# Separate programs for the core with the first part of a sequence and the core with its last part

## The diff under test

The build makes two plans. A head core has no F stream and 18 M supertiles; its part 1 comes from a new function, part1_alone. A tail core has 18 F supertiles and 14 M supertiles, with a distance (LAG) of 6 steps between the streams instead of 2: steps 0 to 5 have F work alone, steps 6 to 17 have both. Every engine branches once, at its start, on the core's number. The flag is gone. On a head core g, u and the other small products rotate over four banks (psG and the idle psX) until the first convolution; on a tail core every second convolution product of the steps with F alone goes to psO. A head core loads wg, wv and wu before wx. The rest (names n to nf or nm, tiles halo, sel5 and totS placed elsewhere) follows from that.

```diff
-LAG = 2
-def GATE_AT(n):
-    return min(LAG + 1, n)
+FULL = 32
+def roles(split):
+    return [(0, split, 2, 0), (split, FULL - split, 2 * split - FULL + 2, 256 * split)]
+ROLES = roles(18)
...
-def make_plan(n):
+def make_plan(nf, nm, LAG):
...
     def part1(k):
         m = k - LAG
-        if m >= n - 1:
+        if m >= nm - 1:
             return last_of_part1()
         f, fp, fn = k, k - 1, k + 1
         conv = f_ok(f)
-        first = k == n
-        second = LAG > 2 and k == n + 1
-        g = n if first else n + 1 if second else f
-        cv = conv or first or second
+        first = k == nm - 2 + LAG
+        g = nf if first else f
+        cv = conv or first

         def ct(i, value=0):
-            t = {1: 4, 3: 5}.get(i) if second else i
-            return t if value else cv and t is not None
+            return i if value else cv

         scan = f_ok(fp)
...
-        add(k == n - 1, "hl", 0)
-        add(LAG > 2 and first, "hl", 1)
+            add(k == LAG + 2 + w, "wl", w)
+        add(k == nm - 3 + LAG, "hl", 0)
+    def part1_alone(k):
+        m = k - LAG
+        if m >= nm - 1:
+            return last_of_part1()
+        if m < 0:
+            for w in range(4):
+                add(True, "ws", k, w)
+            return None
+        first = m == nm - 2
+        def conv(t, *what):
+            for w in what:
+                add(first, w, nf, t)
+        def tile(t):
+            add(True, "g", m, t)
+            add(True, "ge", m, t)
+            if t == 2:
+                conv(5, "sl")
+            conv(t, "xb", "xa")
+            add(True, "u", m, t)
+            add(True, "ue", m, t)
+            conv(t, "tp", "sl")
+        add(True, "sq", "M", m + 1)
+        add(True, "rv", "M", m + 1)
+        add(True, "v", m, 0)
+        add(True, "vs", m, 0)
+        add(m > 0, "mx", m - 1, 1)
+        add(m > 0, "me", m - 1, 1)
+        tile(0)
+        add(True, "xs", "M", m + 1)
+        add(True, "vn", m, 0)
+        tile(1)
+        add(True, "tr", "M", m + 1, 0)
+        add(True, "ev", "M", m + 1, 0)
+        conv(4, "xb", "xa")
+        add(True, "v", m, 1)
+        conv(4, "tp", "sl")
+        add(True, "tr", "M", m + 1, 1)
+        add(True, "ev", "M", m + 1, 1)
+        add(True, "dt", k)
+        add(True, "dq", k)
+        add(True, "vs", m, 1)
+        add(True, "dp", k)
+        conv(5, "xb", "xa", "tp")
+        tile(2)
+        add(True, "vn", m, 1)
+        add(True, "cu", k)
+        add(True, "ce", k)
+        tile(3)
+        add(k == LAG + 1, "gt", 0)
+        add(True, "mx", m, 0)
+        add(True, "me", m, 0)
+        for w in range(6):
+            add(k == LAG + 2 + w, "wl", w)
+        add(k == nm - 3 + LAG, "hl", 0)

...
+    S = "F" if nf else "M"
+    for step in (("sq", S, 0), ("rv", S, 0), ("xs", S, 0), ("tr", S, 0, 0), ("ev", S, 0, 0), ("tr", S, 0, 1), ("ev", S, 0, 1)):
+        add(True, *step)
+    if nf:
+        for k in range(nm + LAG):
+            part1(k)
+    else:
+        for k in range(nm + LAG):
+            part1_alone(k)
...
-def build(nf, nm):
-    assert nf == nm
-    n = nf
+def build():
     nc = bass.Bass("TRN2", target_bir_lowering=False)
-    NT = n * 256
+    NMAX = max(nm for _, nm, _, _ in ROLES)
...
-    xp = din("xp", [NT, D])
-    xc = din("xc", [NT, D])
+    xq = din("xq", [256 * FULL, D])
...
-        psGb = [psG[0][:].bitcast(BF16), psG[1][:].bitcast(BF16)]
+        psG += psX
+        psXO = {"X": [psX[0][:], psX[1][:]], "O": [psO[:, 0:512], psO[:, 512:1024]]}
+        psGb = [bank[:].bitcast(BF16) for bank in psG]
...
+        def role(nf, nm, LAG, base):
+            plan = make_plan(nf, nm, LAG)
+            N = {k: Count(plan, k) for k in sorted({p[0] for p in plan})}
+            g_use, g_cnt, q_use, q_n, o_use, o_n = {}, [0, 0, 0, 0], {}, 0, {}, 0
+            turn, nbanks = 0, 2 if nf else 4
+            x_bank, x_before, o_behind_x, x_last, o_last = {}, {}, {}, {"X": 0, "O": 0}, ("o", 0)
+            for p in plan:
+                kind = p[0]
+                if kind == "xb":
+                    if nbanks == 4:
+                        nbanks, turn = 2, turn % 2
+                    at = "O" if p[1] < min(nf, LAG) and p[2] % 2 else "X"
+                    x_bank[p] = at
+                    x_before[p] = ("x", x_last[at]) if at == "X" else o_last
+                    x_last[at] = N["xb"][p]
+                    if at == "O":
+                        o_last = ("x", N["xb"][p])
+                if kind in ("g", "u", "tr", "dt", "cu", "tf", "tx", "tb", "cb", "z"):
+                    banks = [turn]
+                    keys = [p]
+                elif kind == "sg":
+                    banks, keys = [turn, 1 - turn], [p + (0,), p + (1,)]
+                else:
+                    banks, keys = [], []
+                for b_, key in zip(banks, keys):
+                    g_cnt[b_] += 1
+                    g_use[key] = (b_, g_cnt[b_])
+                    turn = (b_ + 1) % nbanks
+                if kind in ("mx", "ms", "mz") or (kind == "ym" and p[3] == 0):
+                    q_n += 4 if p == ("ms", nm, 0) else 1
+                    q_use[p[:3]] = q_n
+                if kind in ("v", "gt", "gg") or (kind == "ws" and p[2] in (1, 2)) or (kind == "o" and p[3] == 0):
+                    o_n += 2 if kind == "gg" else 1
+                    o_use[p if kind != "o" else p[:3]] = o_n
+                    if o_last[0] == "x":
+                        o_behind_x[o_n] = o_last[1]
+                    o_last = ("o", o_n)
...
+                def load_x_proj():
+                    e.dma_start(out=wx[:, :, 0:512], in_=w_in_v[:, :, C_XBC:C_XBC + 512]).then_inc(d_wx[0], 16)
+                    if nf:
+                        e.wait_ge(ada_mm, 6)
+                    e.dma_start(out=wx[:, :, 512:1024], in_=w_in_v[:, :, C_XBC + 512:C_XBC + 1024]).then_inc(d_wx[1], 16)
+                    e.dma_start(out=wx[:, :, 1024:1552], in_=w_in_v[:, :, C_XBC + 1024:C_DT + 16]).then_inc(d_wx[2], 16)
+                def load_weights():
+                    e.wait_ge(ada_mm, 4)
+                    if nf:
+                        load_x_proj()
+                    for w_, c_, d_ in ((wg, C_G, d_wg), (wv, C_V, d_wv), (wu, C_U, d_wu)):
+                        for hf in range(2):
+                            e.dma_start(out=w_[:, :, hf * 512:(hf + 1) * 512], in_=w_in_v[:, :, c_ + hf * 512:c_ + (hf + 1) * 512]
+                                        ).then_inc(d_, 16)
+                    if not nf:
+                        load_x_proj()
...
+                        bank = psXO[x_bank[step]]
+                        for c in range(2):
+                            by, n_ = x_before[step]
+                            if by == "x" and n_:
+                                e.wait_ge(taps, 6 * n_ - 1 + c)
+                            elif by == "o" and n_:
+                                e.wait_ge(o_free, n_)
+                            if m == 1 and not nf:
+                                e.wait_ge(g_free[2 + c], g_cnt[2 + c])
+                            for kc in range(8):
+                                dst = bank[c][:, 0:259]
+                                if g == nf + nm:
+                                    dst = bank[c][:, 0:140].rearrange("p (s l) -> p s l", l=35)[:, :, 3:35]
+                                r = e.matmul(dst, lhsT=wx[:, kc, (2 * t + c) * 128:(2 * t + c + 1) * 128],
+                                             rhs=hT[g % 2][:, kc, 4:132] if g == nf + nm else hT[g % 2][:, kc, 1:260],
+                                             start=(kc == 0), stop=(kc == 7))
+                            r.then_inc(x_full, 1)
...
+        head, tail = (role(*r) for r in ROLES)
+        def by_core(which):
+            def program(e):
+                with e.If(e.partition_id() % 2 == 0):
+                    head[which](e)
+                with e.Else():
+                    tail[which](e)
+            return program

         block = st.enter_context(nc.Block())
-        block.tensor(pe_prog)
-        block.scalar(act_prog)
-        block.vector(dve_prog)
-        block.gpsimd(pool_prog)
-        block.sync(sp_prog)
+        block.tensor(by_core(0))
+        block.scalar(by_core(1))
+        block.vector(by_core(2))
+        block.gpsimd(by_core(3))
+        block.sync(by_core(4))
...
-        m["xp"] = x_prompt[s, 0:half]
-        m["xc"] = x_prompt[s, hb * half:(hb + 1) * half]
+        m["xq"] = x_prompt[s]
...
```

More of the change, by code:

```diff
@@ L37, in __getitem__ @@
         return self.at[step]
-def make_plan(n):
+def make_plan(nf, nm, LAG):
     plan = []
     def f_ok(s):
-        return 0 <= s < n
+        return 0 <= s < nf
     def m_ok(s):
-        return 0 <= s <= n
+        return 0 <= s <= nm
     def add(ok, *step):
@@ L64, in part1 @@
         conv = f_ok(f)
-        first = k == n
-        second = LAG > 2 and k == n + 1
-        g = n if first else n + 1 if second else f
-        cv = conv or first or second
+        first = k == nm - 2 + LAG
```

(178 more changed lines are left out.)

2093 lines of the change are left out of this document (1037 added, 1056 removed).

## The program it belongs to

```python
h = rms_norm(x, g_pre) * (1 + scale) + shift
z, xbc, dt_raw, u, v, gt = split(h @ w_in)              # 1024, 1536, 16, 1024, 1024, 1024 columns
xbc, conv_new = causal_conv(xbc, conv_prev, conv_w, conv_b)   # width 4, then silu
y, ssm_new = ssd_scan(xs, softplus(dt_raw + dt_bias), a, bm, cm, ssm_prev)   # a state goes from chunk to chunk
ssd_out = (y + d_skip * xs) * silu(z)
gmlp_out = silu(gt) * u * (W_s @ layer_norm(v) + b)     # 128-row chunks, no state
mix = concat(ssd_out, gmlp_out) @ w_out
out = x + gate * rms_norm(mix, g_post)
```

## Where the time went without the edit

| | before |
|---|---|
| median of 3 runs | 1578.1 us (1577.95 to 1578.9) |
| profiled execution, span of the slowest core | 1580.8 us |
| spans of the 8 cores | 1569.7 to 1580.8 us |
| PE (TensorE) busy | 1426.9 us, 90% |
| DVE (VectorE) busy | 1017.2 us, 64% |
| ACT (ScalarE) busy | 861.0 us, 54% |
| POOL (GpSimd) busy | 630.9 us, 40% |

### Its profile

The page is one execution under the profiler, slowest core; times in us unless marked ns, Lnnn a source line. Parts: engine busy times, 40 slices in busy tenths (PEclk is TensorE's granted clock), DMA queues, the critical chain, the costliest instruction groups (busy, mean ns, idle before and its releaser), DMA issues.

```text
span 1580.8 us, 34423 instructions; the slowest of 8 cores (1569.7 to 1580.8 us)
## 1 busy us (share of the span) xinstructions
PE 1426.9 (90%) x11958; PEld 1006.6 (64%) x11958; DVE 1017.2 (64%) x2076; ACT 861.0 (54%) x1489; POOL 630.9 (40%) x478
## 2 busy tenths in 40 slices
PE   5677999999999999998877999999999999999775
PEld 2455767777777777776664666666666666666532
DVE  0256757777777777775644666776766667767532
ACT  1245546666656556654533666566666665666531
POOL 0201212222222222222214566666666666666363
PEclk9668999999999999999987999999999999999887
DMA  8995112333343122212225122112221122222012
GB/s 248 195 183 170 67 62 80 101 103 107 108 108 93 71 80 81 81 54 68 67 68 141 68 81 81 67 69 81 81 80 54 69 81 81 81 81 74 28 63 107
DMA packets 75735, 144.82 MB, mean 92 GB/s; under 512 B 9613, under 2 KB 46487, under 8 KB 75567
## 3 DMA queue, kind: packets, MB, share of 16 engines
q1 hardware_dynamic: 55599, 104.31, 19.6%
q0 software_dynamic: 19968, 38.31, 11.1%
HBM read 121.02 MB, written 38.39 MB: 101 GB/s over the span
## 4 chain that ended last, share of the span: by engine, by line
PE 62%; DVE 14%; issue 8%; ACT 7%; POOL 5%; DMA 3%; SPq 0%; DVEq 0%; ACTq 0%; POOLq 0%
PE psX L959 15%; PE psO L1155 15%; PE psG L923 12%; DVE acc L1488 6%; PE psO L982 5%; POOL EW L860 3%; DVE tmpo L1700 3%; ACT EW L1388 2%; DMA wx<-w_in 2%; PE psG L1028 2%; PE psG L1120 2%; ACT L1287 1%; POOL small L875 1%; ACT acc L1259 1%; DVE xs L1419 1%
## 5 line engine op out<-in xcount | busy, mean ns | idle before, releaser
L1488 DVE SCALAR_TENSOR_TENSOR acc<-psX,smallc,acc 128x256 f32<-128x256 f32 (+1 forms) x1092 | 443.4, 472 | 79.9 <-ACT acc L1259 79.9
L959 PE MATMUL psX<-hT,wx 128*128 128x259 bf16 (+1 forms) x2912 | 371.3, 283 | 54.6 <-DVE acc L1488 47.7
L959 PEld LDWEIGHTS psX<-hT,wx 128*128 128x128 bf16 x2912 | 285.1, 101 | 128.6 <-issue 66.8
L1259 ACT ACTIVATE acc<-psX,smallc 128x256 f32<-128x256 f32 (+1 forms) x364 | 198.6, 558 | 221.5 <-PE psX L959 219.9
L860 POOL TENSOR_TENSOR EW<-EW,mCBT 128x1024 bf16<-128x1024 bf16 x66 | 139.6, 2126 | 205.4 <-ACT EW L1388 205.4
L755 POOL TENSOR_TENSOR small<-small,smallc 128x2 f32<-128x2 f32 (+1 forms) x33 | 23.0, 697 | 346.4 <-DVE small L1429 346.4
L923 PE MATMUL psG<-hM,wu 128*128 128x256 bf16 (+1 forms) x1088 | 126.7, 270 | 11.2 <-ACT sgt L1335 6.4
L923 PE MATMUL psG<-hM,wg 128*128 128x256 bf16 (+1 forms) x1088 | 127.2, 271 | 9.7 <-DVE bufC L1533 7.7
L1155 PE MATMUL psO<-wout,gC 128*128 128x512 bf16 x528 | 130.5, 392 | 4.2 <-DVE tmpo L1700 4.2
L923 PE MATMUL psG<-hT,wz 128*128 128x256 bf16 (+1 forms) x1088 | 128.3, 272 | 1.4 <-ACT bufB L1346 1.1
L1281 ACT ACTIVATE bufA<-acc 128x512 bf16<-128x512 f32 (+1 forms) x132 | 81.9, 621 | 84.0 <-DVE acc L1488 83.5
(11 more groups left out here) (183 smaller groups left out, 2255.0 us busy)
## 6 DMA issues: line engine op xcount, KB each, us to landing
xin<-xp SPq DMA_DIRECT2D x32, 512.0 KB, 4.4
xin<-xc SPq DMA_DIRECT2D x32, 512.0 KB, 4.3
res<-xc SPq DMA_DIRECT2D x32, 512.0 KB, 4.5
yc<-res POOLq DMA_DIRECT2D x32, 512.0 KB, 3.9
ada<-w_ada SPq DMA_DIRECT2D x8, 1024.0 KB, 10.4
ht_scr<-hM SPq DMA_DIRECT2D x16, 512.0 KB, 2.8
gc_scr<-bufC SPq DMA_DIRECT2D x16, 512.0 KB, 2.7
hT<-ht_scr SPq DMA_DIRECT2D x16, 512.0 KB, 4.0
```

The costliest lines, as they stand in the source:

```text
L959: r = e.matmul(dst, lhsT=wx[:, kc, (2 * t + c) * 128:(2 * t + c + 1) * 128], rhs=hT[g % 2][:, kc, 4:132] if g == 2 * n else hT[g % 2][:, k ...
L1259: e.activation(out=dst, in_=src, func=AF.Identity, scale=cw[:, i, 3:4], bias=cb[:, i:i + 1]).then_inc(acc_full, 1)
L1488: op = e.scalar_tensor_tensor(out=dst, in0=src, scalar=cw[:, i, k:k + 1], in1=dst, op0=ALU.mult, op1=ALU.add)
```

## On the chip

New time over old: 0.9651, so faster.

| | before | after |
|---|---|---|
| median of 4 runs each | 1578.03 us | 1522.91 us (1521.41 to 1527.29) |
| ratio to before | | 0.9651, interval 0.9633 to 0.9669 |
| profiled execution, span of the slowest core | 1580.8 us | 1522.3 us |
| spans of the tail cores | 1570.4 to 1580.8 us | 1516.6 to 1522.3 us |
| spans of the head cores | 1569.7 to 1577.8 us | 1482.6 to 1486.6 us |

In a few executions the cores of one die show a lower granted clock (0.80 to 0.92) and end 5 to 13% later; all medians count these executions, all ratios leave them out.

A forecast was written before the change was run, and what follows sets the result against it. PE was taken to bound both parts. For the tail core, which sets the end, +96, -84 and -84 us sum to -72, about 1506 us; predicted 1505 us, range 1485 to 1535 us.

The forecast's parts named there:

- Four more steps with F alone: Part 1, tail core: gains four steps without M work, 24 us each with waits, +96 us.
- The 5 us added for waits: Tail core, step with F alone: VectorE work near 19 us, TensorE about 14 us at full clock; with waits 24 us.
- Two steps with both streams less: Part 1, tail core: loses two steps holding F and M work, about 42 us each, -84 us.
- Part 2 gives 84 us: Part 2, tail core: two supertiles fewer at 42.2 us each, -84 us.
- Which core ends last: Tail core sets the end at about 1506 us; head core ends at about 1475 us, some 30 us to spare.
- 28 us for a step with M alone: Part 1, head core: PE work about two thirds of a 42 us step, 28 us with waits; 16 steps from 90 us.
- The strongest way to end slower: New F-alone steps on tail core: low clock makes them 44 us each, time about 1586 us; slower had chance 0.04.

## Review

### Why the prediction was right, and which terms were off

The forecast was 1505 us in a range of 1485 to 1535 us, faster with 0.94. The measured median is 1522.91 us, in the upper half of the range; 55 us were gained where 73 were forecast.

The main cause of the gain is that the tail core, which sets the end, does two M supertiles less for two F supertiles more. It is shown by moving the border alone. With everything else of the change in place and the rows divided as before, 16 supertiles to each core, the time was that of before (ratio 0.9994); with 17 supertiles on the head core it was 0.9822, and with 18 it is 0.9651. Dropping the useless F stream on the head cores gives nothing by itself: with 16 supertiles they ended 230 us ahead of the tail cores, and nobody waited for them. It is what makes room for the two supertiles.

The forecast for the tail core was a sum of three terms, +96, -84 and -84 us, together -72. Measured, on average of the four tail cores, up to the first g product, from there to part 2, and in part 2: +109.2, -80.5 and -85.6 us, together -56.8. So most of the miss of 15 us is in the first term.

**Four more steps with F alone cost 24 us each, 96 us.** This term was mis-sized, and it left one thing out. In the kernels with 16 and with 18 supertiles on the head core, which differ in the border and the distance that follows from it, the first g product came at 148.2 and at 252.3 us: 104.1 us for four steps, 26.0 us each. The other 5 us, from 143.0 to 148.2 us, were there with no row moved, and the forecast had nothing for them (148.2 us is from another chip than the other two, and each is the mean of four cores of one execution). They begin at the start: a tail core issued its first transfer at 6.4 to 6.8 us, where every core had issued it at 1.1 us before, and a head core at 2.7 us after. In its first 20 us core 5 after also has 11 packets in the two DMA queues that the profile calls instruction queues, and neither core 5 before nor core 0 after has any there. That the fetch of the second program is the cause was not tried.

The estimate of VectorE's work in such a step, near 19 us, was right (18.8 us busy), and so was the 14 us for TensorE at full clock (13.8 us at a clock of 1.00). The 5 us added for waits were too few at the clock that was granted, 0.83: with matmuls of no use in TensorE's gaps the clock was 1.00, the step 23.2 us instead of 26.0, and the kernel 0.6% faster, though there was more work. The waits also stayed that short only because every second convolution product goes to the banks psO. With all of them in psX, as in the kernel before, the step lasted 30.2 us and the kernel was 1.0% slower. The prediction did not name psO at all, and without it the ratio would have been 0.9745 and not 0.9651.

**Two steps with both streams less give 84 us.** A little too much. The 42 us a step came from dividing the whole stretch in which XDD is written, and in it are the slow first steps. Once these are over, one lasts 40.9 us (H is decayed once a step, on core 5 at 381.5, 422.4, 463.3 and 504.2 us after, and at 272.8, 313.7 and 354.6 us before), and only such steps are saved, 81.8 us for two.

**Part 2 gives 84 us.** Right: 652.4 us instead of 737.3 on core 5, that is -84.9, and -85.6 on average of the tail cores.

**Which core ends last.** The prediction said the tail core at about 1506 us, the head core at about 1475 us. Tail cores ended at 1516.6 to 1522.3 us, head cores at 1482.6 to 1486.6 us. The order was right. On core 0 the first g product came at 87.7 us (90 forecast), and part 2 took 1482.6 - 657.6 = 825 us (824 forecast). Between them lie 570 us for 560 forecast, and there two errors cancel in part. The forecast had 28 us for a step with M alone, and a regular one took 26.3 us. But a head core loads wx last, and its first dt product waited for that load, while TensorE was busy for 22 of 40 us. Core 0, a wait between 87 and 200 us, and the stretch around it:

```profile
PE psG L1078 <- DMA wx<-w_in: 14.9, 1, 14.9
```

```profile
87.70:127.65 39.95, 22.14 (x168) 16.61 (x168) 8.96 (x23) 10.44 (x15) 4.26 (x6) 0.74 1.07 227
```

So it was luck that the M steps came out at 450 us as forecast; the stretch behind them took 121 us for 110 forecast.

**The strongest way to end slower** was that the low clock at the start, 0.50 to 0.67 between 80 and 100 us, would hold in the new steps and make them 44 us each. The clock in them was 0.83, and it cost 2.8 us a step, not 20. The first steps with F alone were long for another reason. After the change the first two, between the first three decays of H on core 5, lasted 35.1 and 35.9 us, and with the extra matmuls still 34.6 and 34.3 us, though from 120 to 155 us the clock was then 0.85 instead of 0.74. These two steps hold the preparation of W_s (rowsB and Rhl), which no later step has; it lies in the first two steps of the kernel before as well. In the timeline of core 5 after:

```profile
127.72 1.01 PE L1253 MATMUL psO<-WsT,cmB 128*1 128x512 bf16 x2 [3.94 <-DVE acc L1579]
128.88 1.00 ACT L1450 COPY rowsB<-psO 1x1024 f32<-1x1024 f32 x1 [3.59 <-PE psO L1253]
...
130.13 3.75 PE L1260 MATMUL psO<-rowsB,rowsA 2*128 2x128 f32 x16 [1.40 <-ACT rowsB L1450]
...
133.97 1.01 ACT L1453 CAST Rhl<-psO 128x1024 bf16<-128x1024 f32 x1 [4.09 <-PE psO L1260]
...
136.43 0.48 DVE L1579 SCALAR_TENSOR_TENSOR acc<-psX,smallc,acc 128x256 f32<-128x256 f32 x1 [9.05 <-ACT acc L1342]
```

TensorE and ScalarE hand this work to each other, and the next convolution product comes behind it, so VectorE is idle for 9.05 us here and for 8.90 us in the step before. That is the difference between 35 and 26 us. The new steps come behind the preparation and don't have it. This is read from the trace; no run leaves the preparation out. The weights are still being loaded at that time (DMA share 1.13 from 100 to 120 us), but from 85 to 155 us no wait of TensorE, VectorE or ScalarE on core 5 ended with a load.

### What to carry to other kernels

If cores with one program do unequal useful work, count what each of them has to do, give each its own program, and then move rows until they end together; the program alone gains nothing while the loaded core keeps its rows. Put the loaded core's program where it starts first: here it was the one that started 4 us after the other (not tried the other way round). Price the moved work in the company in which it will run: a step with both streams took 40.9 us and one with M alone 26.3 us (on a head core), so F work beside M costs some 15 us by this estimate, while F alone took 26.0 us for 18.8 us of VectorE. Here 30 to 40 us between tail and head were left, less than the 67 us that another supertile adds to a head core (on average 1417 us with 17, 1485 us with 18).

### What the runs showed of the hardware that was not expected

TensorE did more work in less time. In a step with F alone with TensorE busy 18.28 of 26.0 us the granted clock was 0.83 (a mean of its two levels, 1.2 and 2.4 GHz); with 60 more matmuls in the gaps it was busy 20.81 of 23.2 us at 1.00. The kernel went from a ratio of 0.9651 to 0.9589.

A branch between two programs cost one side more than the other: the first transfer was issued at 1.1 us without the branch, at 2.7 us on the cores that took the first program, and at 6.4 to 6.8 us on those that took the second.

And relief of half of the cores gave the others nothing that shows in the time: with the head cores done 230 us early, it was 0.9994 of that of before.
